# Rope frequencies and norm gains brought to row layout through a DRAM scratch, with the rope angles computed behind h

## The diff under test

Frequencies and rope gains no longer go through TensorE. SyncE stores them from the inputs into a row in DRAM, and later loads that row into all partitions of a tile `table`. The layer norm's gains go straight to their columns by an element-wise DMA. The constants are loaded in two parts, the row loads move from chunk av2 to bx0, and `rope_angles` moves behind the loop that makes h. Lines that only drop names or tiles are left out.

```diff
-ROWS_BY = "av2"
+ROWS_BY = "bx0"
-FREQ_AT = 2 * 512
+FREQ_AT = 2 * DEPTH * ROPE
+TABLE = FREQ_AT + HALF
...
+        table_row = nc.dram_tensor("table_row", (TABLE,), F32).ap()
+        def gain_of(l, u):
+            o = (2 * l + u) * ROPE
+            return table[:, o:o + ROPE].rearrange("p (a c) -> p a c", a=2)
...
 # SyncE
-            sync.dma_start(freq[:], const_in[:, CC["inv_win"].start:CONSTS]).then_inc(pos_loaded, 16)
+            def store_row(start, source):
+                n = source.shape[0]
+                sync.dma_start(table_row[start:start + n].rearrange("(p u) -> p u", u=1), source,
+                               allow_slow_non_contiguous=True).then_inc(row_stored, 16)
+            def load_table(start, stop, stored):
+                sync.wait_ge(row_stored, 16 * stored)
+                sync.dma_start(table[:, start:stop], table_row[start:stop].partition_broadcast(P)).then_inc(table_loaded, 16)
+            sync.dma_start(c_st[:, CC["ident"]], const_in[:, CC["ident"]]).then_inc(const_loaded, 16)
+            from_mask = slice(CC["mask_d"].start, CC["inv_win"].start)
+            sync.dma_start(c_st[:, from_mask], const_in[:, from_mask]).then_inc(const_loaded, 16)
+            store_row(FREQ_AT, const_in[0:HALF, CC["freq"]])
             for t in range(TB):
                 sync.dma_start(pos_i[:, t:t + 1], ...)
-            sync.dma_start(c_st[:], const_in).then_inc(const_loaded, 16)
...
                     if name == ROWS_BY:
...
-                        sync.dma_start(ln_t[0:2 * G, :], rows_in[l, 0:2].rearrange("u (g p) -> (u g) p", p=P)).then_inc(
-                            rows_loaded, 16)
+                        sync.dma_start(sm("ln_col"), rows_in[l, 0:2].rearrange("u (g p) -> p (u g)", p=P),
+                                       allow_slow_non_contiguous=True).then_inc(rows_loaded, 16)
...
                         load(l, name)
+                    if l == 0 and name == "av1":
+                        load_table(FREQ_AT, TABLE, 1)
+                    if l == 0 and name == "bx2":
+                        for k in range(DEPTH):
+                            for u, part in enumerate(("qr", "kr")):
+                                c = k * PARAMS + PC[part].start
+                                store_row((2 * k + u) * ROPE, par_in[0:ROPE, c:c + 1])
+                    if l == 0 and name == "bz0":
+                        load_table(0, FREQ_AT, 1 + 2 * DEPTH)
...
 # TensorE
-                    if rope_frequencies and u:
-                        pe.wait_ge(freq_made, after(0))
-                        pe.wait_ge(lat_taken, after(0))
-                        pe.transpose(ps[:, FREQ_AT:FREQ_AT + P], freq_b[:], ident[:]).then_inc(freq_ready, 1)
...
-                rope_rows(l)
                 project_rows(l, "av3", 3, hx_hi, hx_lo, 4)
                 pe.wait_ge(lat_taken, after(l))
-                pe.wait_ge(gain_taken, after(l))
...
 # VectorE (the gain_rows left after the change is pool_gains, without the two diagonal products)
-                    gain_rows(0)
-                    dve.wait_ge(pos_loaded, 16 * (TB + 1))
-                    dve.tensor_scalar(freq_b[:], ones[:], freq[:, G:G + 1], None, ALU.mult).then_inc(freq_made, 1)
+                    pool_gains(0)
...
-                if l == 0:
-                    dve.wait_ge(freq_ready, after(0))
-                    dve.tensor_copy(freq_row[:], ps[:, FREQ_AT:FREQ_AT + HALF]).then_inc(freq_taken, 1)
-                    dve.wait_ge(freq_taken, after(0))
-                    rope_angles()
                 settle(dve.reciprocal(r_b[:], r_b[:]))
                 for k in range(KD + 1):
...
-                    if k == 3:
-                        dve.wait_ge(gain_ready, after(l))
-                        dve.tensor_copy(sm("ln_col"), ps[:, 2 * 512 + P:2 * 512 + P + 2 * G])
-                        dve.tensor_copy(gain_row[:].rearrange("p q a c -> p (q a c)"), bank(2, P)).then_inc(
-                            gain_taken, 1)
+                if l == 0:
+                    dve.wait_ge(pos_loaded, 16 * TB)
+                    dve.wait_ge(table_loaded, 16)
+                    rope_angles()
                 dve.wait_ge(*end_of(l, "av3"))
...
                     if l == 0:
                         dve.wait_ge(rope_sines, after(0))
+                        dve.wait_ge(table_loaded, 32)
```

More of the change, by code:

```diff
@@ L148, in build @@
         cs_tok = sb("cs_tok", [P, TB, 2, HALF])
-        gain_row = sb("gain_row", [P, 2, 2, HALF])
+        table = sb("table", [P, TABLE])
         q_cos = sb("q_cos", [P, TB, 2, HALF])
@@ L154, in build @@
         eps = sb("eps", [P, 1])
-        gain_d = sb("gain_d", [P, 2 * ROPE])
         ring_at = (nc.sbuf_base - P + 255) // 256 * 256 + P
@@ L190, in build @@
             ("ckvn_lo", [SEQ], F32R))
-        vn_hi, vn_lo, rows, mix_off, ln_t = plan(
+        vn_hi, vn_lo, rows, mix_off = plan(
             36, 58, ("vn_hi", [TB, SEQ], F32R), ("vn_lo", [TB, SEQ], F32R), ("rows", [SEQ], F32),
-            ("mix_off", [G, P], F32), ("ln_t", [P], F32))
+            ("mix_off", [G, P], F32))
         lat_t, krs, r_b, n_t, xh = plan(
@@ L202, in build @@
         (krr,) = plan(83, 84, ("krr", [TB, 2, HALF], F32))
-        pos_i, pos_f, freq = plan(22, 23, ("pos_i", [TB], I32), ("pos_f", [TB], F32), ("freq", [G + 1], F32))
-        ang, turns, freq_b = plan(22.5, 24, ("ang", [TB, HALF], F32), ("turns", [TB, HALF], F32), ("freq_b", [P], F32))
-        (freq_row,) = plan(21.5, 22, ("freq_row", [HALF], F32))
+        pos_i, pos_f = plan(22, 23, ("pos_i", [TB], I32), ("pos_f", [TB], F32))
+        ang, turns = plan(22.5, 24, ("ang", [TB, HALF], F32), ("turns", [TB, HALF], F32))
         (c_st,) = plan(16, 20, ("c_st", [CONSTS], F32))
@@ L257, in sems @@
             return [sem(n) for n in names.split()]
+        table_row = nc.dram_tensor("table_row", (TABLE,), F32).ap()
+        def gain_of(l, u):
+            o = (2 * l + u) * ROPE
+            return table[:, o:o + ROPE].rearrange("p (a c) -> p a c", a=2)
         x_loaded = [sem(f"x_loaded{d}") for d in range(KD)]
-        pos_loaded, par_loaded, const_loaded, rows_loaded, p_loaded, out_stored = sems(
-            "pos_loaded par_loaded const_loaded rows_loaded p_loaded out_stored")
+        pos_loaded, par_loaded, const_loaded, rows_loaded, p_loaded, out_stored, row_stored, table_loaded = sems(
+            "pos_loaded par_loaded const_loaded rows_loaded p_loaded out_stored row_stored table_loaded")
         first_hi_made, first_lo_made, last_half = sems("first_hi_made first_lo_made last_half")
@@ L266, in build @@
         dve_step, act_step = sems("dve_step act_step")
-        ones_made, consts_made, rope_args, rope_sines, freq_made, freq_ready, freq_taken = sems(
-            "ones_made consts_made rope_args rope_sines freq_made freq_ready freq_taken")
+        ones_made, consts_made, rope_args, rope_sines = sems("ones_made consts_made rope_args rope_sines")
         hx_hi_made, hx_made, n_squared, n_summed, n_split, n_total, n_root = sems(
             "hx_hi_made hx_made n_squared n_summed n_split n_total n_root")
-        gain_diag, gain_ready, gain_taken, h_scaled, h_hi_made, h_made = sems(
-            "gain_diag gain_ready gain_taken h_scaled h_hi_made h_made")
+        h_scaled, h_hi_made, h_made = sems("h_scaled h_hi_made h_made")
         lat_squared, lat_var, lat_root, lat_scaled, lat_taken, lat_ready, lat_hi_made, lat_made = sems(
@@ L501, in project, with project_rows @@
                 last.then_inc(done(l, name), 1)
-            def project_rows(l, name, i, hi, lo, b, n=SEQ, rope_frequencies=False, taken=None):
+            def project_rows(l, name, i, hi, lo, b, n=SEQ, taken=None):
                 w_hi, w_lo = chunk(l, name)
@@ L566, in norm_total @@
                 pe.matmul(bank(7), ones_r[:], n_lo[:], start=False, stop=True).then_inc(n_total, 1)
-            def rope_rows(l):
-                pe.wait_ge(gain_diag, after(l))
-                pe.wait_ge(lat_taken, after(l))
-                if l == 0:
[L573 to L576, removed]
             def wake():
@@ L599, in front @@
                 project_rows(l, "av0", 0, hx_hi, hx_lo, 4, taken=(n_root, after(l)))
-                project_rows(l, "av1", 1, hx_hi, hx_lo, 4, rope_frequencies=l == 0)
+                project_rows(l, "av1", 1, hx_hi, hx_lo, 4)
                 project_rows(l, "av2", 2, hx_hi, hx_lo, 4)
-                rope_rows(l)
                 project_rows(l, "av3", 3, hx_hi, hx_lo, 4)
                 pe.wait_ge(lat_taken, after(l))
-                pe.wait_ge(gain_taken, after(l))
                 for i in (3, 2, 1, 0):
@@ L1353, in constants_taken @@
             def constants_taken():
-                dve.wait_ge(const_loaded, 16)
+                dve.wait_ge(const_loaded, 32)
                 dve.tensor_copy(ident[:], c_st[:, CC["ident"]])
@@ L1369, in rope_angles @@
                 full = [P, TB, HALF]
```

(13 more changed lines are left out.)

## The program it belongs to

```python
h = rms_norm(x, norm_g[i])
proj = h @ w_in[i]
# branch A: v = layer_norm(a_v, ln_v_g, ln_v_b), mixed over positions, plus sgu_b
# branch C: q = rms_norm(q, q_norm_g); k = rms_norm(k, k_norm_g)   (128 nope + 64 rope features)
freqs = 10000 ** (-arange(32) / 32)
ang = positions[:, :, None] * freqs            # 512 positions
x1, x2 = x[..., :32], x[..., 32:]
rope = concatenate([x1 * cos(ang) - x2 * sin(ang), x2 * cos(ang) + x1 * sin(ang)])
```

## Where the time went without the edit

| | |
|---|---|
| median of 3 runs | 1360.32 us (1359.97 to 1360.63) |
| profiled execution, its own time | 1360.18 us |
| its span in the profile | 1358.4 us |
| TensorE busy | 1351.6 us, 99% |
| VectorE busy | 702.0 us, 52% |
| ScalarE busy | 560.5 us, 41% |
| GpSimd busy | 607.3 us, 45% |
| chain that ended last | PE 97%, DVE 2%, ACT 1% |
| granted TensorE clock | 1.0 |
| DMA | 68268 packets, 126.32 MB, mean 93 GB/s |

### One profiled run, no edit

One profiled execution on the slowest core, in us unless ns is written; L12 is line 12 of the kernel. 1 busy time (PEld: TensorE's weight loads), 2 busy tenths in 40 slices (PEclk: granted clock), 3 DMA queues, 4 the chain that ended last, 5 costly groups with the idle time before them and its releaser, 6 DMA issues.

```text
span 1358.4 us, 16146 instructions
## 1 busy us (share of the span) xinstructions
PE 1351.6 (99%) x6401; PEld 1137.2 (84%) x6401; DVE 702.0 (52%) x1065; ACT 560.5 (41%) x870; POOL 607.3 (45%) x455
## 2 busy tenths in 40 slices
PE   9999999999999999999999999999999999999998
PEld 8788888888888888888888888888888888888887
DVE  7996445145553223274779955451445432333743
ACT  6365454255552222224444554443555322222242
POOL 3444252444444445454565542334333444544543
PEclk9999999999999999999999999999999999999999
DMA  7222222223222333333333231223222233333332
GB/s 208 93 86 94 63 78 76 91 82 90 81 78 93 94 106 96 109 95 96 102 105 94 85 94 63 78 75 97 78 78 81 90 95 105 96 93 110 103 97 94
DMA packets 68268, 126.32 MB, mean 93 GB/s; under 512 B 9040, under 2 KB 37984, under 8 KB 68192
## 3 DMA queue, kind: packets, MB, share of 16 engines
q1 hardware_dynamic: 66960, 124.72, 30.0%
q10 hardware_dynamic: 1232, 0.55, 0.1%
HBM read 123.15 MB, written 2.10 MB: 92 GB/s over the span
## 4 chain that ended last, share of the span: by engine, by line
PE 97%; DVE 2%; ACT 1%; POOL 0%; issue 0%; DVEq 0%
PE ps L491 31%; PE ps L493 31%; PE ps L492 31%; PE ps L764 1%; PE ps L699 1%; PE ps L800 1%; PE ps L686 1%; PE ps L541 0%; PE ps L551 0%; PE ps L582 0%; DVE n_t L1449 0%; PE ps L556 0%; DVE h_lo L1332 0%; DVE r_b L1444 0%; ACT w_hi L972 0%; PE ps L618 0%
## 5 line engine op out<-in xcount | busy, mean ns | idle before, releaser
L464 POOL TENSOR_TENSOR w_lo<-w_raw,w_hi 128x512 fp32r<-128x512 f32 x222 | 305.6, 1377 | 724.7 <-ACT w_hi L972 724.6
L491 PE MATMUL ps<-h_hi,w_hi 128*128 128x512 f32 (+1 forms) x1160 | 453.0, 390 | 1.0 <-DVE h_lo L1332 1.0
L493 PE MATMUL ps<-h_hi,w_lo 128*128 128x512 f32 (+1 forms) x1160 | 450.5, 388 | 0.0
L492 PE MATMUL ps<-h_lo,w_hi 128*128 128x512 f32 (+1 forms) x1160 | 450.3, 388 | 0.0
L972 ACT ACTIVATE w_hi<-w_raw 128x1024 fp32r<-128x1024 f32 x227 | 238.6, 1054 | 174.2 <-PE ps L493 168.6
L466 POOL TENSOR_TENSOR w_lo<-w_raw,w_hi 128x512 fp32r<-128x512 f32 x222 | 303.8, 1369 | 0.0
L491 PEld LDWEIGHTS ps<-h_hi,w_hi 128*128 128x128 f32 x1160 | 217.9, 188 | 46.7 <-DVE h_lo L1332 2.6
L493 PEld LDWEIGHTS ps<-h_hi,w_lo 128*128 128x128 f32 x1160 | 217.9, 188 | 44.9
L492 PEld LDWEIGHTS ps<-h_lo,w_hi 128*128 128x128 f32 x1160 | 218.0, 188 | 43.3
L1767 DVE SCALAR_TENSOR_TENSOR m_part<-th,ps 128x512 f32<-128x512 f32 x48 | 33.0, 688 | 238.0 <-PE ps L493 237.9
L1197 ACT ACTIVATE th<-ps 128x512 f32<-128x512 f32 x48 | 28.7, 598 | 183.5 <-PE ps L493 183.5
(11 more groups left out here) (329 smaller groups left out, 1997.1 us busy)
## 6 DMA issues: line engine op xcount, KB each, us to landing
w_raw<-w_in SPq DMA_DIRECT2D x180, 512.0 KB, 3.5
w_raw<-w_in SPq DMA_DIRECT2D x92, 128.0 KB, 2.4
w_raw<-w_in SPq DMA_DIRECT2D x36, 256.0 KB, 3.0
x<-x_in SPq DMA_DIRECT2D x8, 256.0 KB, 4.8
w_raw<-w_in SPq DMA_DIRECT2D x32, 64.0 KB, 2.2
out_x<-x SPq DMA_DIRECT2D x7, 256.0 KB, 3.9
p_raw<-p_in SPq DMA_DIRECT2D x2, 512.0 KB, 4.4
w_raw<-w_in ACTq DMA_DIRECT2D x4, 128.0 KB, 3.0
```

Source lines behind the costliest of these rows:

```text
L464: pool.tensor_tensor(w_lo_t[s][:, 0:4, :], w_raw_t[s][:, 0:4, :], w_hi_t[s][:, 0:4, :].bitcast(F32), ALU.subtract)
L491: pe.matmul(o, a_hi, b_hi, start=first, stop=False, skip_group_check=skip)
L492: pe.matmul(o, a_hi, b_lo, start=False, stop=False, skip_group_check=skip)
L493: return pe.matmul(o, a_lo, b_hi, start=False, stop=last, skip_group_check=skip)
```

## A guess before measuring

The prediction took TensorE to bound the kernel, busy 99% of the span, so only its waits and removed work count. Terms of 1.3, 1.2 and 0.1 us summed to 2.6 us saved, giving 1357.7 us, range 1356.4 to 1359.6.

## Timing with the edit

Run time stayed within half a per cent, up by 0.26%.

The changed kernel takes 1363.78 us (median of 8 runs, 1363.14 to 1365.36); the kernel before, in the runs beside it, 1360.32 us (8 runs, 1359.66 to 1360.63). The ratio is 1.0026, with a 95% interval of 1.0017 to 1.0035: slower by 3.5 us. The prediction was 1357.7 us, with 1356.4 to 1359.6.

What follows compares the result with a forecast made beforehand.

Steps and rivals of the forecast that it cites:

- the wait for h: TensorE's second matmul of the chunk after bx3 starts late because VectorE's h_lo comes late; removing this was to save 1.3 us.
- the transposes and the gain product between av2 and av3: TensorE work removed around the small transpose and gain product: 0.59 us in each of two layers, 1.18 in all.
- the transpose of the frequencies: TensorE's transpose of the rope frequencies, no longer needed; its removal was put at 0.1 us.
- the sum: The forecast gain: 1.3 + 1.2 + 0.1 = 2.6 us, 0.19%.
- h would end some 5 us earlier: On VectorE, with frequency wait and angles (4.6 us) behind h and small copies and diagonal products gone; 1.3 us needed.
- The step that failed: On VectorE, angles moved ahead of bn_stats were to leave its start about as early against TensorE; no loss charged.
- the late DMAs: 4-byte packets added to the weights' queue; charged nothing, as weights load three chunks, over 15 us of TensorE work, ahead.
- strongest way to slower: ln_col's 1,024 four-byte elements and scratch waits hold SyncE's queue, delaying weights: 4 us per layer, 1366 us; slower given 0.09.

## Afterwards

### Why the prediction was wrong

The changed kernel was 3.5 us slower (1363.78 against 1360.32 us) where 2.6 us faster was forecast. The main cause is that GpSimd's subtractions of weights ran beside the rope angles at their new place, between the last tile of h and the layer norm's statistics, and stretched them from about 3 us to 6.7. VectorE's chain to ckvn_lo, the low part of the normed latent, had had only 0.46 us to spare before TensorE wanted it. TensorE now waited 3.6 us for it and ran the next nine matmuls at half its clock (granted clock 0.51, starts 0.43 us apart), 1.7 us more. With the frequency store out of the way, one added wait that lets GpSimd's subtractions start only behind the angles took the kernel from 1362.07 to 1357.46 us; leaving out the angles altogether gave 1356.82. The second cause is the frequency store to the scratch ahead of av1's weights: with it (and the load of the frequencies) moved back the changed kernel took 1362.07 instead of 1363.78 us.

It is the overlap, and not the new place by itself. With the early store kept and the angles moved back ahead of the reciprocal the kernel took 1365.13 us: the angles met subtractions there too and took 6.35 us, h came late, and TensorE waited 3.0 us for it. Nor is the store's cost a fixed price: it was 1.7 us with the angles behind h and 5.5 us with them ahead of the reciprocal (1365.13 against 1359.66).

Point by point:

- The prediction said that TensorE bounds the kernel, and that only its waits and its work count. TensorE was busy 1351.6 us in both kernels, and a new wait made most of the loss; but the clock was a third thing, which the prediction left out and which cost 1.7 us.
- It put the gain at 2.6 us: 1.3 for the wait for h, 1.2 for the transposes and the gain product between av2 and av3, 0.1 for the transpose of the frequencies. The gap of 0.59 us in each layer between the chunks av2 and av3 is gone in the changed kernel (starts 0.23 us apart at 43 and at 718 us). The wait for h shrank by 1.0 of the 1.3 us, and was gone with the store moved. Without angles and with the store moved TensorE reached the value product of layer 0 at 78.12 instead of 80.18 us, 2.1 us earlier, where the sum has 2.0 for that layer. With both causes taken away the kernel was 3.0 us faster than the one before (1357.46 against 1360.48), so the sum was about right; what the difference of 0.4 us comes from was not traced.
- It said that h would end some 5 us earlier. It ended 1.1 us earlier (VectorE free of it at 54.98 instead of 56.12). The reciprocal started 3.0 us earlier, at 36.40, not 4.6 or more, as r_b itself came 1.6 us later; and the stretch from the reciprocal's start to the end of h took 18.6 us instead of 16.7, because more of its operations met a subtraction (one h_lo 1.78 instead of 0.69 us).
- **The step that failed:** "The angles themselves then stand before bn_stats, which still starts about as early against TensorE as before." The statistics started at 61.71 instead of 56.12 us, 5.6 us later, while TensorE came 1.1 us earlier. With h some 5 us earlier and the angles at their old 3.3 us they would have started about 1.7 us earlier. Of the 7.3 us between, the stretch of the angles is 3.4, the stretch of h 1.9 and the late r_b 1.6, together 6.9. Three of the 5.6 us reached ckvn_lo, as fewer of the operations between met a subtraction than before. The angles were taken at the length that they had had ahead of the reciprocal, where only their first operation met a subtraction, and the slack of what comes behind the statistics was not read. The two times that tell it were in the trace before: ckvn_lo ends at 79.72, its use starts at 80.18.
- It charged nothing for the late DMAs, on the ground that weights are loaded three chunks ahead. That holds for TensorE's use of av1, but ScalarE rounds av1 in its own order ahead of the root of the norm, and so the delay reached VectorE: 1.7 us by the run with the store moved. Its strongest way to slower named the right kind of thing, a weight chunk held up, but the wrong DMA (the layer norm's gains) and the wrong size (4 us a layer).

A mechanism that fits the stretched angles is stated by the Trainium skill, page "SBUF — State Buffer", section "SBUF: two separate sides": VectorE and GpSimd share one pair of ports, and a VectorE operation in a 2-port mode or with two SBUF inputs (this one against a GpSimd instruction that reads SBUF, as the subtractions do) is shut out until a GpSimd instruction that holds the pair has ended. The trace agrees: the first two slowed operations end within 0.1 us of GpSimd's ends (56.75 and 58.00 against 56.67 and 57.92), and the statistics, which read PSUM, took 2.48 us with subtractions beside them and without.

What stays open: how the frequency store holds up av1. In the four microseconds from 20 to 24 us the DMA engines moved 34 and 12 GB/s in the changed kernel, against 289 and 187 before, and with the store moved 123 and 191; whether that is the store's four-byte elements, its target in DRAM, or both was not tried. Nor is the whole of the 1365.13 us explained that the kernel took with the angles ahead of the reciprocal and the early store: the traced execution is 2 us faster, and shows 3.0 us of waits for h and a clock of 0.59 behind the longest.

### What to carry to other kernels

When a block of small vector operations moves, price it at the length it will have beside what GpSimd does at the new place, not at the length it had; and read the slack of the first thing TensorE wants behind it (end of the tile against start of its use), because a wait can cost clock as well (here 3.6 us of wait cost another 1.7). If such a block meets weight preparation on GpSimd, holding the preparation back for the block's length may be free: here one wait gave 4.6 us, and TensorE waited nowhere for the weights held back. And a DMA ahead of a weight chunk is not free because TensorE has chunks in hand; ask which engine handles that chunk in its own order, and what stands behind it there.

### What the runs showed of the hardware

- A VectorE operation of 128x128 took 0.23 us alone and 1.2 us beside a GpSimd subtraction; one of 128x512 from SBUF 0.69 and 1.78. The reciprocal of 128x512 took 3.35 us both beside GpSimd (from 35.14 with the store moved, with subtractions until 37.4) and without (from 43.26 with the angles ahead of it, where the last subtraction had ended at 42.9), and four bn_stats from PSUM took 2.48 us both ways.
- After a wait of 3.6 us TensorE's granted clock was 0.51 over the next 3.4 us, and after a wait of 2.4 us it was 0.59 over four. With the store moved and the angles ahead of the reciprocal TensorE waited 2.0, 0.4 and 0.4 us for h, and its matmuls behind the last of these start 0.23 us apart.
- The store of 32 four-byte elements from DRAM to DRAM landed 6.8 us after its issue, the four of 64 elements after a median of 7.6, while the four loads of 128 such elements to SBUF landed after a median of 2.6 (3.6 in the kernel before).
